# Modulation in four quarters, with the K and Q projections of the first head group interleaved

**Trace summary.** The page is one execution under the profiler, slowest core; times in us unless marked ns, Lnnn a source line. Parts: engine busy times, 40 slices in busy tenths (PEclk is TensorE's granted clock), DMA queues, the critical chain, the costliest instruction groups (busy, mean ns, idle before and its releaser), DMA issues.

```text
span 2192.4 us, 25579 instructions
## 1 busy us (share of the span) xinstructions
PE 1971.3 (90%) x9063; PEld 1172.4 (53%) x9063; DVE 1211.5 (55%) x1313; ACT 474.5 (22%) x704; POOL 107.3 (5%) x164
## 2 busy tenths in 40 slices
PE   2679999999999989899769999999999999999997
PEld 2457787788787778778643333333333333333332
DVE  5957456545665655533554555445545554554555
ACT  5223422232223212522101111111111111111111
POOL 2001000000000000200000000000000000000000
PEclk8789999999999999999879999999999999999998
DMA  9926175345555655734439999999999999999995
GB/s 374 379 103 221 57 254 197 107 144 201 203 183 194 217 175 176 244 100 144 186 107 417 407 414 414 403 402 402 411 403 405 409 411 401 397 411 400 397 412 231
DMA packets 133756, 630.97 MB, mean 288 GB/s; under 512 B 14112, under 2 KB 14216, under 8 KB 80064
## 3 DMA queue, kind: packets, MB, share of 16 engines
q1 hardware_dynamic: 126640, 602.98, 71.5%
q0 software_dynamic: 7056, 27.18, 3.8%
HBM read 628.49 MB, written 11.57 MB: 292 GB/s over the span
## 4 chain that ended last, share of the span: by engine, by line
PE 51%; DMA 35%; DVE 9%; issue 3%; ACT 1%; POOL 1%; SPq 1%; DVEq 0%; POOLq 0%; ACTq 0%
DMA m_raw<-in_w 31%; PE psum L1508 10%; PE psum L1510 10%; PE psum L1509 10%; PE psum L1798 9%; PE psum L1787 3%; DMA ada_raw<-in_w_ada 2%; DVE ada_acc L1081 2%; PE psum L1826 2%; PE psum L1559 1%; PE psum L1695 1%; PE psum L1585 1%; PE psum L1683 1%; DVE ada_acc L1127 1%; DVE h L1339 1%
## 5 line engine op out<-in xcount | busy, mean ns | idle before, releaser
L1798 PE MATMUL psum<-m_raw,xT 128*64 128x512 f32 x1056 | 513.1, 605 | 69.2 <-DMA m_raw<-in_w 59.2
L1799 PE MATMUL psum<-m_raw,xT 128*64 128x512 f32 x1056 | 515.5, 607 | 0.0
L1508 PE MATMUL psum<-w_hi,act_hi 128*128 128x512 f32 x1152 | 467.0, 405 | 28.8 <-DVE act_lo L1059 7.8
L1510 PE MATMUL psum<-w_hi,act_lo 128*128 128x512 f32 x1152 | 454.3, 394 | 0.0
L1509 PE MATMUL psum<-w_lo,act_hi 128*128 128x512 f32 x1152 | 453.8, 394 | 0.0
L1440 DVE TENSOR_TENSOR x<-x,psum 128x1024 f32<-128x1024 f32 x264 | 321.9, 1221 | 203.8 <-PE psum L1787 203.7
L1798 PEld LDWEIGHTS psum<-m_raw,xT 128*64 128x64 f32 x1056 | 122.1, 136 | 322.5 <-issue 320.2
L1064 DVE TENSOR_TENSOR w_lo<-w_raw,w_hi 128x1024 fp32r<-128x1024 f32 x144 | 175.8, 1223 | 212.6 <-ACT w_hi L781 210.7
L1508 PEld LDWEIGHTS psum<-w_hi,act_hi 128*128 128x128 f32 x1152 | 219.3, 190 | 82.4 <-DVE w_lo L1064 9.3
L1510 PEld LDWEIGHTS psum<-w_hi,act_lo 128*128 128x128 f32 x1152 | 219.3, 190 | 48.0
L1509 PEld LDWEIGHTS psum<-w_lo,act_hi 128*128 128x128 f32 x1152 | 219.7, 191 | 43.6
(11 more groups left out here) (264 smaller groups left out, 1469.6 us busy)
## 6 DMA issues: line engine op xcount, KB each, us to landing
m_raw<-in_w SPq DMA_DIRECT2D x396, 1024.0 KB, 23.5
ada_raw<-in_w_ada SPq DMA_DIRECT2D x128, 512.0 KB, 3.9
w_raw<-in_w_in SPq DMA_DIRECT2D x112, 512.0 KB, 4.8
ada_raw<-in_w_ada SPq DMA_DIRECT2D x32, 1024.0 KB, 9.7
w_raw<-in_w_out SPq DMA_DIRECT2D x32, 512.0 KB, 3.8
x_st<-in_x SPq DMA_DIRECT2D x4, 1024.0 KB, 15.8
x<-in_x POOLq DMA_DIRECT2D x4, 1024.0 KB, 14.3
h_dram<-h POOLq DMA_DIRECT2D x4, 1024.0 KB, 7.6
```

The lines of the kernel that those rows point to most:

```text
L1508: mm(psum[:, t, :], act_hi[:, k, tok], wh, start=k == 0, stop=False)
L1510: m = mm(psum[:, t, :], act_lo[:, k, tok], wh, start=False, stop=k == KT - 1)
L1798: mu = mm(psum[0:SLOTS, 4, :], xT[:, k, :], m_raw[c][:, cols], start=k == 0, stop=k == KT - 1)
L1799: mv = mm(psum[SLOTS:P, 4, :], xT[:, k, :], m_raw[c + 1][:, cols], start=k == 0, stop=k == KT - 1)
```

**Starting point.**

- time, median of 3 runs: 2196.22 us (2194.11 to 2200.01)
- time of the profiled execution: 2194.04 us
- its span in the trace: 2192.4 us
- PE busy: 1971.3 us (90%)
- DVE busy: 1211.5 us (55%)
- ACT busy: 474.5 us (22%)
- POOL busy: 107.3 us (5%)
- chain that ended last: PE 51%, DMA 35%, DVE 9%, issue 3%, ACT 1%, POOL 1%
- HBM read: 628.49 MB

**Reference program.**

```python
c_act = jax.nn.silu(c)
mod = c_act @ w_ada[l] + b_ada[l]
sh1, sc1, g1, sh2, sc2, g2 = jnp.split(mod[:, None, :], 6, axis=-1)
h = rms_norm(x, norm1_w[l]) * (1.0 + sc1) + sh1
z = h @ w_in[l]
qa, ka, va, fa, qb, kb, vb, gb = jnp.split(z, splits, axis=-1)
qa = rms_norm(qa.reshape(B, S, H, d), q_norm_w[l]).transpose(0, 2, 1, 3)
ka = rms_norm(ka.reshape(B, S, H, d), k_norm_w[l]).transpose(0, 2, 1, 3)
log_f = jax.nn.log_sigmoid(fa.astype(jnp.float32) + forget_bias[l].astype(jnp.float32))
o_a = forgetting_attention(qa, ka, va, log_f.transpose(0, 2, 1))
...
o_b = retention(qb, kb, vb).transpose(0, 2, 1, 3)
...
x = x + g1 * mix
h2 = rms_norm(x, norm2_w[l]) * (1.0 + sc2) + sh2
y = hierarchical_moe(h2.reshape(B * S, D), w_coarse[l], b_coarse[l], w_fine[l], b_fine[l],
                     w1[l], w3[l], w2[l])
x = x + g2 * y.reshape(B, S, D).astype(x.dtype)
```

**Change tried.**

- The first modulation is summed in quarters of the width: each of the four groups takes 512 columns of the shift and the same 512 of the scale, by two loads of 512 KB where there was one of 1 MB. x is loaded ahead of it.
- K and Q of the first head group are projected together, in 16 chunks that alternate between K (even) and Q (odd); four chunks belong to each quarter. Q has PSUM banks 4 to 7. Bank 7 also takes the column sums of a quarter, so the last token tile of Q is summed in four parts: three are copied out by ScalarE, and VectorE joins them.
- The column sums of a quarter are added over the partitions after the four chunks of the quarter before.
- The forget matmuls, both norms, both sets of transposes and the forget gate of the first head group move into the projection of V.
- Eight modulation pieces are summed in V's stage, 32 in the second head group's as before, 44 in each stage of the retention; before there were 16, 32, 40 and 40.
- In the load queue the modulation pieces of a chunk stand two weight chunks later.

```diff
 ADA = 1024
-ADA0_GROUPS = 2 * D // ADA
+ADA0_COLS = 512
+ADA0_GROUPS = D // ADA0_COLS
+ADA0_K = ADA0_COLS // P
 ADA0_RING = 4
+SUM_COLS = 2 * ADA0_K
 ADA_GROUPS = 2
...
-        ada0_raw = at("ada0_raw", [P, ADA0_RING, 2 * ADA], F32, B0)
+        q_parts = at("q_parts", [P, ADA0_GROUPS - 1, COLS], F32, B0 + 40960)
+        ada0_raw = at("ada0_raw", [P, ADA0_RING, 2, 2, ADA0_COLS], F32, B0)
         ada0_acc = at("ada0_acc", [P, 2, ADA], F32, B0 + 32768)
...
         def first_chunk(g):
 
-            return WC if g == 0 else 0
+            return 2 * WC if g == 0 else 0
 
         pieces, group_at = {}, {}
         next_piece = 0
-        for stage, (c0, c1, count) in enumerate(((WC, 18, KT), (0, 18, 2 * KT), (0, 30, 40), (0, 28, 40))):
+        for stage, (c0, c1, count) in enumerate(((16, 21, 8), (0, 18, 32), (0, 30, 44), (0, 28, 44))):
...
+            def load_first(c):
+
+                hold(sp, w_split, c + 1)
+                k = 2 * (c // 2)
+                sp.dma_start(w_raw[:, c % WRING, :].rearrange("p (k n) -> p k n", k=2),
+                             w_in[:, k:k + 2, FOX_COL[c % 2]:FOX_COL[c % 2] + COLS]).then_inc(w_in_sem[c % WRING], 16)
+
+            for t in range(TT):
+                sp.dma_start(x_st[:, t, :], x_rows[t]).then_inc(x_in[t], 16)
+            first_after = {(0, 4): (0, 1), (0, 6): (2, 3), (1, 1): (4,), (1, 2): (5,), (1, 5): (6,), (1, 6): (7,)}
+            for g in (2, 3):
+                first_after.update({(g, 0): (4 * g,), (g, 2): (4 * g + 1,), (g, 5): (4 * g + 2,), (g, 7): (4 * g + 3,)})
             for g in range(ADA0_GROUPS):
-                m, a = g // 2, g % 2
                 for n in range(KT // 2):
 
                     hold(sp, ada0_used, KT * g + 2 * n + 2)
-                    sp.dma_start(ada0_raw[:, n % ADA0_RING, :].rearrange("p (k n) -> p k n", k=2),
-                                 w_ada[:, 2 * n:2 * n + 2, D * a + ADA * m:D * a + ADA * (m + 1)]).then_inc(ada0_in[n % ADA0_RING], 16)
-                    if g == 0 and n < TT:
-                        sp.dma_start(x_st[:, n, :], x_rows[n]).then_inc(x_in[n], 16)
-                    if 8 * a + n in (6, 8, 10, 12):
-                        load_w(w_in, FOX_COL[0], 4 * m + (8 * a + n - 6) // 2, 0)
+                    for a in range(2):
+                        sp.dma_start(ada0_raw[:, n % ADA0_RING, :, a, :],
+                                     w_ada0[:, 2 * n:2 * n + 2, a, ADA0_COLS * g:ADA0_COLS * (g + 1)]).then_inc(ada0_in[n % ADA0_RING], 16)
+                    for c in first_after.get((g, n), ()):
...
             for g in range(GROUPS):
                 for c in range(first_chunk(g), FOX_W):
                     load_w(w_in, FOX_COL[c // WC] + COLS * g, c, FOX_W * g)
-                    load_ada(g, c)
+                    load_ada(g, c - 2)
             for g in range(GROUPS):
                 for c in range(RET_W):
                     load_w(w_in, RET_COL[c // WC] + COLS * g, c, GROUPS * FOX_W + RET_W * g)
-                    load_ada(GROUPS + g, c)
+                    load_ada(GROUPS + g, c - 2)
+                load_ada(GROUPS + g, RET_W - 2)
...
-            for m in range(2):
-                for c in range(4 * m, 4 * m + 4):
-                    round_w(c, 0, 0)
-                modulate(m)
+            act.wait_ge(xt_out, 4 + 4 * TT)
+            round_w(0, 0, 0)
+            round_w(1, 0, 0)
+            for g in range(ADA0_GROUPS):
+                modulate(4 * g)
+                modulate(4 * g + 1)
+                if g == 0:
+                    round_w(2, 0, 0)
+                round_w(4 * g + 3, 0, 0)
+                modulate(4 * g + 2)
+                modulate(4 * g + 3)
+                if g < ADA0_GROUPS - 1:
+                    for c in range(4 * g + 4, 4 * g + 7):
+                        round_w(c, 0, 0)
+
+                    act.wait_ge(w_used, WRING + 4 * g + 4)
+                    act.activation(q_parts[:, g, :], psum[:, 7, :], ACT.Copy).then_inc(q_part_out, 1)
...
+                    if g == 0:
+                        if c == 17:
+                            take_z(zst, z0)
+                            take_z(v_sb, z0 + 1, TT - 1, TT)
+                        if c == 19:
+                            for h in range(HG):
+                                take_heads(kT, h, h, head_cols[:, 1:2])
+                        if c == 20:
+                            forget_log()
+                            for h in range(HG):
+                                if h == 2:
+                                    forget_round()
+                                take_heads(qT, HG + h, h, head_cols[:, 0:1])
+                    else:
                         fox_tail(g - 1, c)
...
             def mod0(m):
 
-                dve.wait_ge(ada0_sum, 2 + 2 * m + 2)
-                sh, sc = slice(8 * m, 8 * m + 8), slice(16 + 8 * m, 24 + 8 * m)
-                dve.tensor_tensor(mod_cols[:, sh], psum[:, 5 + m, 0:8], vec_cols[:, sh], ALU.add)
-                chain(dve.tensor_tensor(mod_cols[:, sc], psum[:, 5 + m, 8:16], vec_cols[:, sc], ALU.add))
-                dve.scalar_tensor_tensor(mod_cols[:, sc], mod_cols[:, sc], 1.0, vec_cols[:, 96 + 8 * m:104 + 8 * m],
+                dve.wait_ge(ada0_sum, 2 + m + 1)
+                sh, sc = slice(ADA0_K * m, ADA0_K * (m + 1)), slice(KT + ADA0_K * m, KT + ADA0_K * (m + 1))
+                sums = psum[:, 7, 0:SUM_COLS]
+                dve.tensor_tensor(mod_cols[:, sh], sums[:, 0:ADA0_K], vec_cols[:, sh], ALU.add)
+                chain(dve.tensor_tensor(mod_cols[:, sc], sums[:, ADA0_K:SUM_COLS], vec_cols[:, sc], ALU.add))
+                dve.scalar_tensor_tensor(mod_cols[:, sc], mod_cols[:, sc], 1.0, vec_cols[:, 96 + ADA0_K * m:96 + ADA0_K * (m + 1)],
                                          ALU.add, ALU.mult).then_inc(mod0_ready, 1)
...
+            def between(g, k):
+
+                if g == 0:
+                    if k == 7:
+                        take_vectors()
+                    if k in (10, 14):
+                        split_w((k - 10) // 4, 0)
+                    if k == 12:
+                        dve.wait_ge(f_rounded, 1)
+                        dve.tensor_tensor(f_lo[:, :, :], f_raw[:, :, :], f_hi[:, :, :].bitcast(F32), ALU.subtract).then_inc(f_split, 1)
+                    return
+                h0 = ADA0_K * (g - 1)
+                if k == 1:
+                    mod0(g - 1)
+                if k in (2, 3):
+                    split_h(h0 + k - 2)
+                if k in (5, 6):
+                    split_h(h0 + k - 3)
+                if k in (9, 12):
+                    split_w(4 * g + (k - 9) // 3, 0)
+                if g == 1 and k in (4, 7):
+                    split_w(2 + k // 7, 0)
+                if g > 1 and k in (0, 4):
+                    split_w(4 * g - 2 + k // 4, 0)
+
...
             for g in range(ADA0_GROUPS):
-                a = g % 2
                 for k in range(KT):
                     n = k // 2
...
-                split_h(k)
+                    between(g, k)
+            mod0(ADA0_GROUPS - 1)
+            split_w(14, 0)
+            split_h(12)
+            split_h(13)
+            split_w(15, 0)
+            split_h(14)
+            split_h(15)
+
+            def join_parts(chain):
+
+                dve.wait_ge(q_part_out, ADA0_GROUPS - 1)
+                chain(dve.tensor_tensor(q_parts[:, 0, :], q_parts[:, 0, :], q_parts[:, 1, :], ALU.add))
+                chain(dve.tensor_tensor(q_parts[:, 0, :], q_parts[:, 0, :], q_parts[:, 2, :], ALU.add))
+                wait_z(dve, 1, TT - 1)
+
+                dve.wait_ge(z_out, 3 * TT - 1)
+                dve.tensor_tensor(v_sb[:, TT - 1, :], q_parts[:, 0, :], psum[:, 7, :], ALU.add).then_inc(z_out, 1)
...
-                    if g == 0 and c == 9:
+                    if g == 0 and c == 20:
                         forget_gate()
-                    if g == 0 and c == 12:
                         forget_sum()
-                    if g == 0 and c == 14:
                         forget_rest()
                     if g > 0 and c < 2:
                         attention_dve(6 + c, g - 1, body)
-                    if c == (11 if g == 0 else 2):
+                    if c == (16 if g == 0 else 2):
                         dve.tensor_copy(head_sel[:, :], one_head[:, HG * P * g:HG * P * (g + 1)]).then_inc(sel_ready, 1)
                     sum_ada(g, c)
-                    if c in (9, 17):
-                        square_heads(z0 + c // 16, body)
-                    if c in (10, 18):
-                        norm_heads(2 * g + c // 16)
+                    if g == 0:
+                        if c == 17:
+                            square_heads(z0, zst, body)
+                        if c == 18:
+                            norm_heads(0, zst)
+                            join_parts(body)
+                            square_heads(z0 + 1, v_sb, body)
+                        if c == 19:
+                            norm_heads(1, v_sb)
```

(123 more changed lines are left out.)

3 lines of the change are left out of this document (added).

**Predicted.** Loads of modulation weights and VectorE's column sums were taken to bound the first 125 us, then TensorE up to the attention. 36 us gained, less 9 for a longer first stage and 3 of waiting, gave 24; forecast 2170 us, range 2158 to 2186.

**Effect.** The edit hardly moved the run time (+0.18%).

| | before | after |
|---|---|---|
| time, median of 20 runs each | 2195.49 us | 2199.73 us |
| lowest to highest | 2191.55 to 2200.85 | 2194.89 to 2205.01 |
| ratio after / before (95% interval) | | 1.0018 (1.0011 to 1.0025) |
| span of the profiled execution | 2192.4 us | 2199.8 us |
| PE busy | 1971.3 us | 1982.2 us |

The kernel is slower by 0.18%, where 2170 us were forecast. The first score comes earlier, and more than that is lost behind it.

A forecast was written before the change was run, and what follows sets the result against it.

The forecast's parts named there:

- the later stages were put down as free: Stages behind the first score: four more modulation pieces each, claimed to be off the path, with no time given.
- the first stage was to grow by 9 us: First stage: four MB more in the load queue (10 to 12 us) and more VectorE splits; taken as 9 us longer.
- its unlikely other side: First stage: matmuls at half clock overrun their quarter, 10 us a quarter more, 15 us waits in V, 2205 us; slower 0.03.
- The forecast's 0.214 us: TensorE's time per matmul up to the attention, from 117 matmuls in 25 us; 2.56 us for one projection row block.
- Moving 16 of the 24 blocks into the gaps of the first stage: K's and Q's projection blocks before V: 16 go into first-stage gaps, worth 41 us.
- 24 more forget matmuls: After the last column sum: 48 forget matmuls come late instead of 24, costing 5 us.
- 3 us of waits in V: V's projection: its blocks, forget matmuls and transposes nearly cover the norms, join and forget gate; 3 us of waiting left.
- The two norms and the forget gate inside V: V's projection: K's and Q's norms, 13 us each, one after the other, then join and forget gate, about 36 us.
- 238.9 us for the first score of the kernel before: Start of attention: time read for the first attention score before the change, from which the gain was taken.
- 213 us for the first score after the change: Start of attention: first score expected near 213 us instead of 238.9, from 24 us gained and perhaps a few more.

**Why the forecast was wrong: the gain was there, and the piece table took it back.**

**The outcome, and its main cause.** Forecast were 2170 us; the kernel took 2199.73 us, against 2195.49 before (ratio 1.0018, 1.0011 to 1.0025). The first attention score of the kernel comes 15.4 us earlier (217.5 us instead of 232.9), but the second head group loses 10.1 us and the retention 11.3 us behind it. The cause is the new table of modulation pieces (8, 32, 44, 44 instead of 16, 32, 40, 40), by which the groups of 16 pieces end at other chunks: in the second head group at chunks 4 and 14 instead of 9 and 18. The new numbers alone, put into the kernel before, made it 23 us slower (2218.46 us, ratio 1.0102, 1.0085 to 1.0119), 10 us of it in the second head group, which sums 32 pieces either way. The kernel after with the ends back at 9 and 18 took 2182.47 us (ratio 0.9939, 0.9923 to 0.9956) and lost nothing there.

**How a group end costs.** At the end of a group VectorE needs TensorE's transposes of the sums before it can clear the accumulator and go on. TensorE does them in its own order, behind the projection of that chunk. VectorE is ahead by then, since it has to have the weight splits ready. So it stood still for 13.6 us at chunk 4 and 6.6 us at chunk 14, and its weight splits stood behind that wait in its program order. TensorE then waited 10.5 us for splits in this stage, against 3.2 before, and 13.2 us against 6.3 for everything. The other 3 us are the same 810 matmuls taking longer: TensorE is busy for 175.9 us of the stage instead of 172.8, at a granted clock of 0.97 instead of 0.98. With the two waits and their 16 transposes left out, the stage took 174.1 us instead of 189.2; the transposes are 1.6 us of that. With the old load order, or with the new table in the kernel before, the stage lost about as much (9.5 and 9.9 us), but there the last thing that TensorE waited for was ScalarE's copies of a finished projection (12.6 and 11.7 us). So the wait of VectorE is what all of these have in common, and not the way by which it reaches TensorE. At chunks 9 and 18 the wait is shorter (4.2 and 3.2 us), as VectorE has to wait for the finished projection there in any case, to norm its heads. It is not free: with no wait and no transposes at all the stage is 5.0 us below the kernel before.

**The step that failed most: the later stages were put down as free.** The forecast said that four more pieces in each retention stage lie off the path, and gave them no time. From the last score of the first head group on, 21.4 us were lost. The pieces themselves are a smaller part: with 48 in each retention stage, but groups ending at chunks 9, 18 and 27, the retention took 415.5 us. The kernel before with the same load order took 408.6 there, with 40 in each. So 16 pieces more, with the ends that go with them, cost 6.9 us; which of the two it is was not separated. What was not looked at is where a group ends, which follows from the running sum of all the pieces: eight pieces fewer in the first head group shifted every end behind it, in a stage whose own number did not change. Busy time could not show it, because the cost is a wait in program order. The Trainium skill (Perfetto Trace Analysis, Identifying the Most-Contended Engine) calls the engine with the highest occupancy the most contended one and says to work on it first, with measures of its own for TensorE's headroom. By busy time that is TensorE here, at 90%, but what changed its time sat on VectorE, 55% busy before and after.

**The second step that failed: the first stage was to grow by 9 us, and grew by 20.9.** The last column sum came at 144.5 us instead of 123.6. Of this, 11.1 us fall in the first group of sums (its column sums begin at 52.0 us instead of 40.9). x now stands ahead of all modulation weights, and VectorE's first sum starts at 19.25 us instead of 8.21. Most of that comes back, as VectorE waits only 3.0 us more for loads in the rest of the group, where it waited 11.5 in the kernel before. But its first weight split, which had stood behind the first group and now stands in the middle of it, costs a wait of 6.3 us. The rounded weight that it needs stands in ScalarE's order behind 16 copies of the transposed x (32.1 to 41.6 us), and two splits in the group take 2.4 us more. No run moved x or the split alone, so how the 11.1 us divide is read from the trace and not shown.

The other 9.8 us fall in the three later quarters, which the forecast timed by the loads and VectorE alone. In them TensorE set the pace. The 96 matmuls that run while the third quarter is summed take 24.9 us (88.3 to 113.2), 0.259 us each on average where the forecast had 0.214. The first 14 of them ran at half clock (granted 0.50, 1.2 GHz), 0.427 us from start to start; the others at the full 2.4 GHz (granted 1.00), 0.227 us apart. Of the matmuls that begin at 58.3 and at 118.6 us, 12 and 7 were slow. That makes 33 at 0.2 us too much, or 6.6 us; the same stretch of the kernel before has 12 such matmuls (from 77.3 us). Ahead of those at 88.3 and 118.6 us TensorE did only 16 one-column matmuls in 5.4 us: so long pass, one after the other, Q's partial copy, the column sums, the modulation, the rounding and the first split. With a sixth of the matmuls left out, the last column sum came at 137.1 us and the first score 8.0 us earlier. The forecast had named this as its unlikely other side: matmuls at half clock that do not fit their quarter, so that the sums wait for TensorE. It came true in part, with half clock not for a whole quarter but for its start, and that was enough to make TensorE the slower of the two.

The forecast's 0.214 us was a misreading too. It divided 25 us by 117 matmuls, and 12 of those are short transposes of 128 columns. The 105 of 512 columns are 0.227 us apart at full clock. The Trainium skill (TensorE: Matmul & The Clock Gate, the section on 56 ns) gives 215.7 ns from start to start for 512 columns at the full clock. The trace has 227 ns in a stream where each matmul has its own weight load, and the measurement decides.

**The steps that held.** Moving 16 of the 24 blocks into the gaps of the first stage, against 24 more forget matmuls and 3 us of waits in V, was to bring 33 us; from the last column sum to the first score the kernel after takes 73.0 us and the one before 109.3, a gain of 36.3. The way was right and the sizes were a little off: at 0.227 us a matmul the 16 blocks are 43.6 us and not 41. The two norms and the forget gate inside V, one after the other, left TensorE little to wait for: 2.2 us at the transposes and 1.4 at the next projection. Behind them 11 matmuls ran at half clock, 2.2 us more.

**A misread row, and some luck.** The forecast took 238.9 us for the first score of the kernel before. It was the start of one of the longest pieces in the chain; the first score is at 232.9, and a list of the longest pieces does not show it. So its 213 us for the first score after the change looks near the measured 217.5 by luck only: 24 us off the right row would have been 209.

**The load order** was given no term, and its size bears that out. Alone in the kernel before it made the time 2191.72 us (ratio 0.9982, 0.9972 to 0.9992); taken out of the kernel after, that took 2202.18 us, with an interval of its ratio that overlaps the one of the kernel with it.

**What stays open.** The 11.3 us in the retention belong to the piece table too: the table alone cost the kernel before 13.2 us there, and other ends with more pieces gave 9.5 of them back. How they divide over the single ends in the retention, and how much the moved pieces take of them, was not tried.

**What to carry to other kernels.**

When work is dealt out along a running counter, list where its sync points fall before and after, in every stage behind the change, and not only how much work each stage gets. A point at which a helper engine waits for the bottleneck engine belongs where it waits anyway; elsewhere it eats the helper's lead, and the bottleneck waits later. When filler work for TensorE goes into a stage paced by others, read the granted clock from the start of each burst and not as an average, and add the serial handover of each round. Before a count is divided into a stretch of time, look at which shapes it counts.

**What the runs showed of the hardware that was not expected.**

After each handover of about 5 us in the first stage, the next 7 to 14 matmuls of 512 columns ran 0.427 us apart at a granted clock of 0.50, and those behind them 0.227 us apart at 1.00. ScalarE's waiting for weight loads fell from 130.8 us to 4.9 us between 453 and 870 us with the load order alone, and this stretch became only about 5 us shorter. In the load queue of the first stage, loads of 512 KB with 2 KB rows moved at 360 GB/s with the queues at a share of 1.00 (75 to 100 us), where loads of 1 MB with 4 KB rows had moved 401 GB/s at 1.02 (50 to 75 us in the kernel before); whether the rows or the size of a load make the difference was not tried. It cost nothing in the three later quarters, as VectorE waited for no modulation load from 55 to 150 us.
